# Low halves of 20 weight pieces of a decoder layer moved from GpSimd to VectorE

## The chip, the cores and the metric

One Trainium2 chip, all 8 cores. Each core computes 128 of the 1024 output rows and shares nothing with the others. The metric is the device time of the slowest core, in microseconds (us).

## The reference, cut to what matters

```
x = x + 0.5 * rms_norm(swiglu_ffn(rms_norm(x, g), ffn1_w_in, ffn1_w_out), g)      # first FFN
z = rms_norm(x, g) @ w_mix_in                                                     # q k v lr og cu gates
o = gla_chunked(q, k, v, log_a)                                                   # gated linear attention
y_gla  = (rms_norm(o) * silu(og)) @ gla_w_proj
u = causal_depthwise_conv(ua * sigmoid(ub))                                       # 31 taps
y_conv = silu(layer_norm(u)) @ conv_w_proj
x = x + rms_norm((sigmoid(ga) * y_gla + sigmoid(gb) * y_conv) @ w_mix_out, g)
x = x + 0.5 * rms_norm(swiglu_ffn(rms_norm(x, g), ffn2_w_in, ffn2_w_out), g)      # last FFN
```

Everything is float32; d_model 1024, d_ff 2816, 1024 tokens, one layer.

## The kernel before, in words

A core computes the first FFN for its window of 1024 tokens, then a state for the 7 token tiles ahead of its own, and the mixer and the last FFN for its own tile of 128 tokens. This text is about the last 250 us: the mixer from its v columns on, and the last FFN.

Float32 products are made of three passes of a faster type: each operand is a high half and a low half, and a block of 128 rows is high*high, high*low and low*high (`three`, L916 to L918). The weights of mixer and last FFN come in 73 pieces of 1 MB (`PIECES`): k, q, og, C, then v (16 to 19), ga (20 to 23), gb (24 to 27), gp (28 to 31), cp (32 to 35), mo (36 to 39), 22 of "in" (40 to 61) and 11 of "dn" (62 to 72). They go through a ring of nine slots; the load of a piece waits on SyncE's queue, in order, for the release of the piece that lay in its slot before, and a slot is released when TensorE has used it. So piece 33 (cp) waits for the end of gb 1, whose last piece lay in its slot. ScalarE copies a landed piece into `w_hi` (`hi_upto`, L1458), and then VectorE (`lo_upto`, L2161) or GpSimd (`lo`, L2582) subtracts it from the raw piece, which gives `w_lo`. The list `BY_POOL` says whose pieces are whose: 24 pieces on GpSimd (all of v and ga; 25, 27, 29, 31, 37, 39 of gb, gp and mo; 41, 44, 46, 49, 52, 54, 57, 60, 62, 65 of the last FFN).

Every engine works through its own list in order. TensorE's order here is: the products with v, each with its state product S; ga 0; the attention output O; ga 1; the channel mean of the convolution ("mean"); gb 0; its variance ("var"); transposes of the normed output (oT); gb 1; rs; gp 0, gp 1; cp 0, cp 1; the four pieces of mo with the transposes of y between them; transposes of x2; the products of "in" (0 to 10), each followed by the transpose of the hidden block before it (hT); and the blocks of "dn". VectorE's order is: levels of the attention mask and the 248 convolution taps (`taps`, L2218, four of them in flight at a time); low halves up to gb 0; the mean's subtraction (L2349), `on` (L2352), low halves of gb 1; `var_sb`; low halves of gp 0; `rs_diag` (L2362), `oT_lo`; low halves of gp 1 and cp 0; the gates; low halves of cp 1, mo and in 0 among `merge` and `merged_rest`; x2 (L2428); and in the last FFN for each j `hidden` (L2451), `hidT_lo` of the block before (L2444), and low halves up to five pieces beyond in j. GpSimd has, beside its pieces, only small root computations (`one_rstd`, `halves_rstd`, `rs_conv`).

Of the kernel before, what the change touches and what calls it, by code (L numbers as in the profile page):

```python
# [21 lines left out]
TAPS = 31  # L22
EPS = 1e-6
P = 128
KT = D // P
# [21 lines left out]
PIECES = [(name, i, half) for name, i in [("k", 0), ("q", 0), ("og", 0), ("og", 1)] for half in range(2)]  # L47
# [20 lines left out]
                          key=lambda s: max((p for p, t in enumerate(PIECE_SLOT) if t == s), default=USES[s][2])))  # L68

SPLIT = [p for p, (name, _, _) in enumerate(PIECES) if name != "C"]  # L70
BY_POOL = [p for p, (name, _, _) in enumerate(PIECES) if name in ("v", "ga") or name in ("gb", "gp", "mo") and p % 2 == 1]
BY_POOL += [p for p, (name, _, _) in enumerate(PIECES) if name in ("in", "dn") and p % 8 in (1, 4, 6) and p < len(PIECES) - 5]


def piece(name, i=0, half=0):
# [4 lines left out]
def through(name, i=0):  # L80

    return max(p for p, (n, j, _) in enumerate(PIECES) if (n, j) == (name, i))
# [174 lines left out]
def build(nc, x, ffn1_w_in, ffn1_w_out, ffn1_post_g, w_mix_in, gla_w_gate_up, gla_b_gate, gla_w_proj, conv_w_proj,  # L257
# [19 lines left out]
    with ctx:  # L277
# [58 lines left out]
        def split(name, kb, shape, hi_kb=None):  # L336

            size = 4 * shape[1] * shape[2] / 1024
            return (at(f"{name}_x", kb, shape), at(f"{name}_lo", kb, shape, FR),
                    at(f"{name}_hi", kb + size if hi_kb is None else hi_kb, shape, FR))  # L340
# [29 lines left out]
        MT_lo, MT_hi = at("MT_lo", 160, [P, KT, GATE], FR), at("MT_hi", 176, [P, KT, GATE], FR)  # L370
        on = at("on", 160, [P, HEADS, DV])
        _, oT_lo, oT_hi = split("oT", 164, [P, KT, P])
        yc = at("yc", 172, [P, 2, 512])
        _, yT_lo, yT_hi = split("yT", 176, [P, KT, P])
        x2 = at("x2", 184, [P, D])
        post_row = at("post_row", 188, [P, D])
        _, x2T_lo, x2T_hi = split("x2T", 160, [P, KT, P])
        _, hidT_lo, hidT_hi = split("hidT", 128, [P, FB, P], 168)
        rankT = at("rankT", 184, [P, TT, 2, P], FR)
# [119 lines left out]
        def evacuated(*name):  # L499

            return bank_read[BANK_OF[name]], turn(*name) + 1
# [9 lines left out]
        def lo_done(p, part=0):  # L511

            pool = sum(1 for q in BY_POOL if q <= p)
            return (piece_lo_pool, pool) if p in BY_POOL else (piece_lo, SPLIT.index(p) + 1 - pool + part)

        def hi_done(p, part=0):

            return piece_hi, SPLIT.index(p) + 1 + part
# [1190 lines left out]
        def _(dve):  # L1709
# [444 lines left out]
            def lo_upto(last):  # L2154

                for p in [q for q in SPLIT if splits[0] <= q <= last]:
                    if p not in BY_POOL:
                        s = PIECE_SLOT[p]
                        for part, c in enumerate(parts_of(p)):
                            dve.wait_ge(*hi_done(p, part))  # L2160
                            TT_(w_lo[s][:, c], raw[s][:, c], w_hi[s][:, c], ALU.subtract).then_inc(piece_lo, 1)  # L2161
                splits[0] = max(splits[0], last + 1)
# [43 lines left out]
            def taps(first, last):  # L2206

                for i in range(first, last):
                    group, step = divmod(i, 4 * TAPS)
                    w, k = step // 4, 4 * group + step % 4  # L2210
                    src = u_c[:, k, HALO - TAPS + 1 + w:HALO - TAPS + 1 + w + P]
                    tap = cw[:, KT * w + k:KT * w + k + 1]
                    if w == 0:
                        dve.wait_ge(*evacuated("C", k))
                        op = TS(conv[:, k, :], src, tap, cols[:, V_CB + k:V_CB + k + 1], ALU.mult, ALU.add)
                    else:
                        dve.wait_ge(conv_step, i - 3)
                        op = STT(conv[:, k, :], src, tap, conv[:, k, :], ALU.mult, ALU.add)  # L2218
                    op.then_inc(conv_step, 1)
# [56 lines left out]
            def select(lv):  # L2276

                dve.wait_ge(*full("LV", lv))
                if lv:
                    dve.wait_ge(*evacuated("LV", lv - 1))  # L2280
                else:
                    dve.wait_ge(a_zero, 1)
                dve.nop(nofuse=True)
                if lv == LEVELS:
                    op = dve.copy_predicated(A_sb[:, :, :], masks[:, lv:lv + 1, :].to_broadcast([P, HEADS, P]),
                                             bank("LV", lv).rearrange("p (c n) -> p c n", n=P))
                else:
                    n = 1 << lv
                    right = "p c (s a n) -> p c s a n"
                    op = dve.copy_predicated(  # L2290
                        A_sb[:, :, :].rearrange(right, a=2, n=n)[:, :, :, 1, :],
                        masks[:, lv:lv + 1, :].rearrange(right, a=2, n=n)[:, :, :, 1, :].to_broadcast([P, HEADS, P // (2 * n), n]),
                        bank("LV", lv)[:, 0:GATE // 2].rearrange("p (c s n) -> p c s n", c=HEADS, n=n))
                read(op, "LV", lv)
# [40 lines left out]
            outer_rest(7)  # L2335
            select(6)
            select(LEVELS)
            taps(151, KT * TAPS)
            lo_upto(through("gb", 0))


# [129 lines left out]
        def _(pool):  # L2471
# [86 lines left out]
            def one_rstd(src, dst, count, scale, n):  # L2558

                pool.nop(nofuse=True)  # L2560
                PS(src, src, scale, EPS, ALU.mult, ALU.add).then_inc(late_eps, 1)
                pool.wait_ge(late_eps, n)
                PT(dst, src, half_c[:, 0:count], ALU.pow).then_inc(late_rs, 1)

            def halves_rstd(column, squares, eps, n, nth):

                first, second, root = [stat[:, c:c + 1] for c in range(column, column + 3)]
                pool.wait_ge(late_sq, squares)
                pool.nop(nofuse=True)
                PS(first, first, 1.0, eps, ALU.mult, ALU.add).then_inc(late_eps, 1)  # L2570
                pool.wait_ge(late_eps, n)
                pool.wait_ge(late_sq, squares + 1)
                pool.nop(nofuse=True)
                PT(first, first, second, ALU.add).then_inc(late_sum, 1)
                pool.wait_ge(late_sum, nth)
                PT(root, first, half_c[:, 0:1], ALU.pow).then_inc(late_rs, 1)

            def lo(p):

                s = PIECE_SLOT[p]  # L2580
                pool.wait_ge(*hi_done(p))
                PT(w_lo[s][:, :], raw[s][:, :], w_hi[s][:, :], ALU.subtract).then_inc(piece_lo_pool, 1)  # L2582
# [31 lines left out]
            for pair in range(KT // 2):  # L2614
                pool.wait_ge(operand_hi, hi_count("past", pair - 1) if pair else hi_count("past0", 0))
                PT(past_lo[:, 0:OWN, pair, :, :], past_x[:, 0:OWN, pair, :, :], past_hi[pair][:, :, :, :].rearrange("p a t n -> p t a n"),
                   ALU.subtract).then_inc(operand_lo_pool, 1)
            for p in BY_POOL[0:8]:
                lo(p)
            pool.wait_ge(late_sq, HEADS)  # L2620
            one_rstd(stat[:, 16:20], stat[:, 20:24], HEADS, 1.0 / DV, 1)
            for p in BY_POOL[8:10]:
                lo(p)
            pool.wait_ge(*evacuated("var"))
            PT(rs_conv[:, :], var_sb[:, :], half_c[:, 0:1], ALU.pow).then_inc(conv_rs, 1)
            for p in BY_POOL[10:14]:
                lo(p)
            halves_rstd(24, HEADS + 1, EPS, 2, 1)
            for p in BY_POOL[14:15]:
                lo(p)  # L2630
            pool.wait_ge(late_sq, HEADS + 3)
            one_rstd(stat[:, 27:28], stat[:, 28:29], 1, 1.0 / D, 3)
            for p in BY_POOL[15:]:
                lo(p)
            halves_rstd(29, HEADS + 4, 4.0 * EPS, 4, 2)


# [39 lines left out]
```

## Time and profile before

| | us |
|---|---|
| three runs | 1100.91, 1104.65, 1119.77 (median 1104.65) |
| profiled execution, span of its slowest core (core 5) | 1113.0 |
| the same, core 0 | 1092.7 |
| TensorE busy, share of the slowest core's span | 93% |
| VectorE, ScalarE, GpSimd | 72%, 44%, 37% |

The profiled execution's own time is known only as its span; the runs are timed apart. Two of its cores (4 and 5) ran 18 to 20 us longer than the six others, at a lower granted clock and late already when the mixer begins, so the rows below are those of core 0, whose span is among the six.

### The profile page before, as it was taken

What the parts mean: (1) busy time and instruction counts of PE and PEld (TensorE: products, weight loads), DVE (VectorE), ACT (ScalarE), POOL (GpSimd) and SP (SyncE); (2) the same over time, 40 slices, a digit from 0 to 9 for tenths busy, and PEclk for the clock granted to TensorE, in tenths of its full rate; (3) what the DMA queues carried; (4) which work ended last, traced back from release to release, by engine and by line L of the source; (5) the groups of instructions that cost most, each with busy time, mean ns of one, the idle gap of its engine ahead of it and who ended that gap; (6) DMA issues with size and microseconds to landing.
All of it is one profiled execution on the core that took longest, in us unless ns stands there. A gap on an engine that the chain in (4) does not pass through costs nothing. (4 is left out here: it accounts for less than half of the span.)

```text
span 1113.0 us, 12586 instructions; the slowest of 8 cores (1089.9 to 1113.0 us)
## 1 busy us (share of the span) xinstructions
PE 1040.6 (93%) x4600; PEld 853.3 (77%) x4600; DVE 796.6 (72%) x1047; ACT 489.5 (44%) x660; POOL 411.8 (37%) x238
## 2 busy tenths in 40 slices
PE   6999999999999999899999999999896959869897
PEld 3688888888888888678888888788794857757676
DVE  5998575666656564875656687556999993987966
ACT  4543333333333332333333584449533234747664
POOL 0607555545554442000000332001543489456450
PEclk9999999999999999998888899999898888998999
DMA  8213444243435334873476771228640256699995
GB/s 247 73 68 107 110 107 117 80 123 98 109 78 142 95 102 124 258 229 91 150 242 185 229 243 56 76 73 228 154 151 1 77 189 192 214 301 294 286 327 180
DMA packets 138605, 172.68 MB, mean 155 GB/s; under 512 B 6960, under 2 KB 91312, under 8 KB 137136
## 3 DMA queue, kind: packets, MB, share of 16 engines
q1 hardware_dynamic: 138544, 171.88, 52.3%
q8 instruction: 37, 0.61, 0.2%
q14 instruction: 24, 0.20, 0.1%
HBM read 151.15 MB, written 20.71 MB: 154 GB/s over the span
## 5 line engine op out<-in xcount | busy, mean ns | idle before, releaser
L2582 POOL TENSOR_TENSOR w_lo<-raw,w_hi 128x2048 fp32r<-128x2048 f32 x24 | 140.8, 5875 | 102.1 <-ACT w_hi L1458 102.0
L2478 POOL TENSOR_TENSOR ws<-pw,ws 128x512 fp32r<-128x512 f32 x80 | 118.6, 1485 | 115.0 <-ACT ws L1292 85.0
L2161 DVE TENSOR_TENSOR w_lo<-raw,w_hi 128x2048 fp32r<-128x2048 f32 (+1 forms) x42 | 121.0, 2903 | 34.6 <-ACT w_hi L1458 34.5
L1458 ACT ACTIVATE w_hi<-raw 128x2048 fp32r<-128x2048 f32 (+1 forms) x66 | 123.2, 1890 | 38.4 <-DMA raw<-in_ffn_w_in 18.0
L2478 POOL TENSOR_TENSOR ws<-s_sum,ws 128x512 fp32r<-128x512 f32 x59 | 77.0, 1313 | 84.3 <-ACT ws L1292 84.3
L1887 DVE TENSOR_TENSOR f_l<-f_raw,f_h 128x1024 fp32r<-128x1024 f32 x55 | 70.3, 1280 | 45.5 <-ACT f_h L1449 45.4
L1449 ACT ACTIVATE f_h<-f_raw 128x1024 fp32r<-128x1024 f32 x55 | 58.2, 1059 | 86.2 <-PE PG L865 33.6
L1292 ACT ACTIVATE ws<-s_sum 128x512 fp32r<-128x512 f32 x60 | 36.6, 629 | 122.9 <-DVE s_sum L1763 72.1
L2218 DVE SCALAR_TENSOR_TENSOR conv<-u_c,cw,conv 128x128 f32<-128x128 f32 x240 | 90.3, 449 | 0.0
L1292 ACT ACTIVATE ws<-pw 128x512 fp32r<-128x512 f32 x84 | 52.5, 628 | 79.3 <-PE PU L764 77.5
L1786 DVE TENSOR_TENSOR u<-PU,u 128x512 f32<-128x512 f32 x40 | 27.6, 691 | 73.1 <-PE PU L764 73.0
L863 PE MATMUL PU<-f_h 128*128 128x512 f32 x176 | 73.4, 417 | 3.5 <-DVE f_l L1887 3.5
L2524 POOL TENSOR_SCALAR st<-st 128x1 f32<-128x1 f32 x4 | 2.0, 504 | 199.7 <-ACT junk L1250 199.7
L864 PE MATMUL PU<-f_l,f_h 128*128 128x512 f32 x176 | 73.0, 415 | 0.0
L865 PE MATMUL PU<-f_h,f_l 128*128 128x512 f32 x176 | 72.9, 414 | 0.0
L1786 DVE TENSOR_TENSOR u<-PG,u 128x512 f32<-128x512 f32 x60 | 41.4, 691 | 34.9 <-PE PG L764 31.8
L863 PE MATMUL PG<-f_h 128*128 128x512 f32 x132 | 56.5, 428 | 1.1 <-DVE f_l L1884 1.1
L865 PE MATMUL PG<-f_h,f_l 128*128 128x512 f32 x132 | 56.4, 427 | 0.0
L864 PE MATMUL PG<-f_l,f_h 128*128 128x512 f32 x132 | 56.4, 427 | 0.0
L863 PEld LDWEIGHTS PU<-f_h 128*128 128x128 f32 x176 | 36.0, 205 | 11.7 <-DVE f_l L1887 4.4
L865 PEld LDWEIGHTS PU<-f_h,f_l 128*128 128x128 f32 x176 | 36.1, 205 | 7.6
L864 PEld LDWEIGHTS PU<-f_l,f_h 128*128 128x128 f32 x176 | 36.1, 205 | 7.4
(437 smaller groups left out, 2863.7 us busy)
## 6 DMA issues: line engine op xcount, KB each, us to landing
raw<-in_ffn_w_in SPq DMA_DIRECT2D x44, 512.0 KB, 10.3
pw<-in_ffn_w_in SPq DMA_DIRECT2D x42, 512.0 KB, 8.6
raw<-in_w_mix_in SPq DMA_DIRECT2D x20, 1024.0 KB, 6.7
f_raw<-f_d SPq DMA_DIRECT2D x77, 256.0 KB, 3.3
f_raw<-in_ffn_w_out SPq DMA_DIRECT2D x66, 256.0 KB, 4.3
f_d<-s_buf SPq DMA_DIRECT2D x11, 1024.0 KB, 7.2
raw<-in_ffn_w_out SPq DMA_DIRECT2D x11, 1024.0 KB, 14.5
raw<-in_w_mix_in SPq DMA_DIRECT2D x16, 512.0 KB, 8.2
```

Source lines behind the costliest of these rows:

```text
L863: pe.matmul(dst, f_h[s][:, 0, tok], f_h[s][:, 1, :], start=first, stop=False)
L864: pe.matmul(dst, f_h[s][:, 0, tok], f_l[s][:, 1, :], start=False, stop=False)
L865: return pe.matmul(dst, f_l[s][:, 0, tok], f_h[s][:, 1, :], start=False, stop=final)
L1292: A(ws[:, SLOTS.index(slot or name), 0, :, :], form_source(name, par), ACT.Copy).then_inc(form_hi, 1)
L1449: A(f_h[s][:, :, :], f_raw[:, r, :, :], ACT.Copy).then_inc(f_hi, 1)
L1458: A(w_hi[PIECE_SLOT[p]][:, c], raw[PIECE_SLOT[p]][:, c], ACT.Copy).then_inc(piece_hi, 1)
L1786: TT_(dst[:, par, :], BANK[PRODUCTS[product][2]][par], buf[:, par, :], ALU.add).then_inc(taken, 1)
L1887: TT_(f_l[s][:, :, :], f_raw[:, r, :, :], f_h[s][:, :, :], ALU.subtract).then_inc(f_lo, 1)
L2161: TT_(w_lo[s][:, c], raw[s][:, c], w_hi[s][:, c], ALU.subtract).then_inc(piece_lo, 1)
L2218: op = STT(conv[:, k, :], src, tap, conv[:, k, :], ALU.mult, ALU.add)
L2478: PT(ws[:, i, 1, :, :], form_source(name, par), ws[:, i, 0, :, :], ALU.subtract).then_inc(form_lo, 1)
L2582: PT(w_lo[s][:, :], raw[s][:, :], w_hi[s][:, :], ALU.subtract).then_inc(piece_lo_pool, 1)
```

## The change

`BY_POOL` keeps only the four pieces of v. The 20 others are taken by `lo_upto` on VectorE, each where its turn in the order of pieces comes. One call is added: the low halves of ga 0 (20 and 21) are made after tap 180 instead of after all 248 taps. The semaphores' counts follow from the list. The loads, the high halves and the products are as they were.

```
-BY_POOL = [p for p, (name, _, _) in enumerate(PIECES) if name in ("v", "ga") or name in ("gb", "gp", "mo") and p % 2 == 1]
-BY_POOL += [p for p, (name, _, _) in enumerate(PIECES) if name in ("in", "dn") and p % 8 in (1, 4, 6) and p < len(PIECES) - 5]
+BY_POOL = [p for p, (name, _, _) in enumerate(PIECES) if name == "v"]
...
-            taps(151, KT * TAPS)
+            taps(151, 180)
+            lo_upto(through("ga", 0))
+            taps(180, KT * TAPS)
             lo_upto(through("gb", 0))
...
-            for p in BY_POOL[0:8]:
+            for p in BY_POOL:
                 lo(p)
             pool.wait_ge(late_sq, HEADS)
             one_rstd(stat[:, 16:20], stat[:, 20:24], HEADS, 1.0 / DV, 1)
-            for p in BY_POOL[8:10]:
-                lo(p)
             pool.wait_ge(*evacuated("var"))
             PT(rs_conv[:, :], var_sb[:, :], half_c[:, 0:1], ALU.pow).then_inc(conv_rs, 1)
-            for p in BY_POOL[10:14]:
-                lo(p)
             halves_rstd(24, HEADS + 1, EPS, 2, 1)
-            for p in BY_POOL[14:15]:
-                lo(p)
             pool.wait_ge(late_sq, HEADS + 3)
             one_rstd(stat[:, 27:28], stat[:, 28:29], 1, 1.0 / D, 3)
-            for p in BY_POOL[15:]:
-                lo(p)
             halves_rstd(29, HEADS + 4, 4.0 * EPS, 4, 2)
```

## Rows read from the trace of the kernel before

**Rows 1.** Cores: span and mean granted clock of each.
```profile
core 0: 1092.7 us, clock 0.968
...
core 5: 1113.0 us, clock 0.942
```

**Rows 2.** Waits, core 0, 840 to 1093 us: total, times, longest.
```profile
PE PG L916 <- POOL w_lo L2582: 15.3, 3, 14.2
...
PE PU L848 <- DVE x L2428: 7.1, 1, 7.1
...
PE PU L1200 <- DVE hidden L2451: 4.5, 3, 3.0
```

**Rows 3.** Timeline of TensorE, core 0: start, duration, then the instruction.
```profile
883.42 0.28 PE L918 MATMUL PG<-w_hi,MT_lo 128*128 128x256 f32 x1
897.94 0.77 PE L916 MATMUL PG<-w_hi,own_hi 128*128 128x512 f32 x1 [14.24 <-POOL w_lo L2582]
...
905.98 0.59 PE L1126 MATMUL PU<-v_sb,A_sb 128*128 128x256 f32 x2
...
914.88 1.95 PE L1135 MATMUL PG<-conv,ones_m 128*128 128x128 f32 x16
916.59 0.48 PE L916 MATMUL PG<-w_hi,own_hi 128*128 128x512 f32 x1
...
922.18 1.84 PE L1145 MATMUL PU<-ones_m,conv_sq 128*128 128x1 f32 x16
...
927.11 0.77 PE L916 MATMUL PG<-w_hi,own_hi 128*128 128x512 f32 x1 [2.16 <-DVE w_lo L2161]
...
934.44 0.46 PE L1152 MATMUL PU<-rs_diag,ones_m 128*128 128x128 f32 x2
```

**Rows 4.** Timeline of GpSimd, core 0.
```profile
862.06 6.02 POOL L2582 TENSOR_TENSOR w_lo<-raw,w_hi 128x2048 fp32r<-128x2048 f32 x1 [11.38 <-ACT w_hi L1458]
872.11 39.27 POOL L2582 TENSOR_TENSOR w_lo<-raw,w_hi 128x2048 fp32r<-128x2048 f32 x4 [4.03 <-ACT w_hi L1458]
```

**Rows 5.** Source line L2582, core 0: duration in ns, least/median/most.
```profile
L2582 POOL TENSOR_TENSOR w_lo<-raw,w_hi x24: 4495/4745/25686, 818.6 to 1059.7; 128x2048 fp32r<-128x2048 f32 x24
```

**Rows 6.** Timeline of VectorE, core 0.
```profile
843.56 2.71 DVE L2218 SCALAR_TENSOR_TENSOR conv<-u_c,cw,conv 128x128 f32<-128x128 f32 x10
...
865.34 28.10 DVE L2218 SCALAR_TENSOR_TENSOR conv<-u_c,cw,conv 128x128 f32<-128x128 f32 x97
...
917.19 3.16 DVE L2349 TENSOR_TENSOR conv<-conv,mean_sb 128x1024 f32<-128x1024 f32 x1
...
921.84 5.12 DVE L2161 TENSOR_TENSOR w_lo<-raw,w_hi 128x2048 fp32r<-128x2048 f32 x1
...
929.67 4.62 DVE L2362 TENSOR_SCALAR rs_diag<-ident,rs_conv 128x128 f32<-128x128 f32 x1 [0.44 <-POOL rs_conv L2625]
...
974.68 5.63 DVE L2428 SCALAR_TENSOR_TENSOR x<-m_g,stat,FACC 128x512 f32<-128x512 f32 x2 [0.17 <-POOL stat L2576]
...
1069.95 2.29 DVE L2161 TENSOR_TENSOR w_lo<-raw,w_hi 128x2048 fp32r<-128x2048 f32 x1 [0.75 <-ACT w_hi L1458]
```

**Rows 7.** Groups of VectorE, core 0, 912 to 1084 us: busy us, mean ns.
```profile
L2161 DVE TENSOR_TENSOR w_lo<-raw,w_hi 128x2048 fp32r<-128x2048 f32 x32 | 99.0, 3105 | 33.0 <-ACT w_hi L1458 32.8
```

**Rows 8.** Timeline of ScalarE, core 0.
```profile
870.12 3.71 ACT L1458 ACTIVATE w_hi<-raw 128x2048 fp32r<-128x2048 f32 x2
...
881.36 3.70 ACT L1458 ACTIVATE w_hi<-raw 128x2048 fp32r<-128x2048 f32 x2
```

**Rows 9.** Windows, core 0: length, busy PE, PEld, DVE, ACT, POOL, clock, DMA share, GB/s.
```profile
865.00:883.00 18.00, 18.00 (x120) 16.53 (x119) 18.00 (x59) 6.82 (x6) 13.97 (x2) 1.00 0.71 244
883.00:898.00 15.00, 0.76 (x7) 0.59 (x6) 10.44 (x40) 3.84 (x4) 15.00 (x2) 0.60 0.42 140
...
936.00:1072.00 136.00, 118.46 (x511) 94.07 (x510) 109.49 (x74) 88.28 (x87) 64.83 (x18) 0.95 0.98 301
...
982.00:1054.00 72.00, 66.42 (x284) 53.09 (x284) 57.84 (x41) 49.77 (x48) 41.37 (x10) 0.95 0.99 301
```

## The prediction

> **What bounds the kernel now.** I read the cores first: the slowest core's span is 1113.0, but its lateness was there before the mixer began, so I work on core 0 with 1092.7 [rows 1]. The median of the runs, 1104.65, lies 12.0 above that span; I carry these 12.0 over unchanged and subtract what core 0 gains.
>
> Next the list of waits, from the products with v to the end. The longest that names a moved instruction is TensorE's wait for GpSimd's low halves: 15.3 in three times, 14.2 of it at once [rows 2]. TensorE's timeline shows where: its last state product ends at 883.7, and ga 0 begins at 897.94 [rows 3]. GpSimd's timeline shows why: piece 20 is begun at 872.11 and is one of four that take 39.27 together [rows 4], and one low half of the whole kernel took 25.69 where the median is 4.75 [rows 5]. During just that time VectorE does 97 taps in 28.10, 0.29 each [rows 6]. Elsewhere 10 taps take 2.71, 0.27 each. So the taps lose hardly anything and the GpSimd instruction stands still until they are over.
>
> The two engines disturb each other later too, then at VectorE's cost: a low half alone takes 2.29, but the one at 921.84 takes 5.12, and `rs_diag`, an operation on 128 columns, takes 4.62 [rows 6]. Over 912 to 1084 the mean is 3.105 for 32 of them [rows 7].
>
> Last I asked what bounds the rest. From 936 to 1072 the DMA engines are busy 0.98 of the time and move 301 GB/s [rows 9]. A piece of 1.049 MB takes 3.48 at that rate; the 40 pieces from 33 on take 139, which is the length of this stretch. TensorE is busy 118.46 of those 136. So two things matter: when this stream can begin, and whether anything behind it is tighter.
>
> **The change, step by step.** Up to tap 151 nothing moves; GpSimd's last v piece runs 862.06 to 868.08 as before [rows 4].
>
> *ga 0.* From 865.3, 29 taps at 0.29 end at 873.7. The high halves of 20 and 21 are there at 873.8 [rows 8]. Two low halves at 2.29 end at 878.4, before TensorE's 883.7. Its 14.2 wait goes. A product of 24 matmuls takes 5.6 when the engine was busy (gb 0, 916.59 to 922.18) and 8.0 after the gap (ga 0, 897.94 to 905.98) [rows 3]; the granted clock averaged 0.60 in the gap and 1.00 ahead of it [rows 9]. So ga 0 ends at 883.7 + 5.6 = 889.3, 16.7 earlier. O takes 914.88 - 905.98 - 5.6 = 3.3 and ends at 892.6.
>
> *What is late next: ga 1.* Its pieces 22 and 23 wait behind the 68 taps that are left: 878.4 + 68 x 0.27 = 896.8, then 899.1 and 901.4 (with 0.29 it is 1.4 later). Their high halves are there at 885.1 [rows 8]. So TensorE has a new wait, 892.6 to 899.1, 6.5 long. I take the product after it as one after a gap, 8.0: ga 1 ends at 907.1 where it ended at 914.9, a gain of 7.8. (With 5.6 it would be 10.2.) More than half of the first gain is handed back here.
>
> *Mean, gb 0, var, oT.* Pieces 24 and 25 follow 23 on VectorE and end at 906.0, ahead of their use. From 914.88 to 922.18 are 7.3, from there to the end of oT (927.11 - 2.16 = 924.95) 2.8: new ends 914.4 and 917.2.
>
> *gb 1.* Before, it waited 2.16 for VectorE, then took 7.3 (927.11 to 934.44). VectorE's path from the mean's end (916.8) to the low half of 26 (926.96) is 10.1. In it are the subtraction at 3.16 and that low half at 5.12, both beside GpSimd. Alone the low half is 2.29, and the subtraction, half as many columns, some 1.2 (an estimate, half of 2.29): 10.1 - 2.8 - 2.0 = 5.3. Piece 27 is added, 2.3. From the new mean's end, 909.0, this gives 916.6, ahead of 917.2. The wait goes, gb 1 is warm at 5.6 and ends at 922.8: **11.6 earlier** than 934.4. The bounds of this term are the two unknowns: 14.0 if ga 1 isn't cold, and 5.8 if VectorE's durations don't shrink (third rival).
>
> *rs.* `var_sb` is done about 916.7, the low halves of 28 and 29 (29 is new here) at 921.3, then `rs_diag`. TensorE wants it at 922.8, so 29 is hidden by gb 1; without that cover it costs 2.3.
>
> *The stream.* Pieces 33 and 34 may load when gb 1 has ended, so the stream begins 11.6 earlier. The slots of 35 to 47 come free with gp, cp and mo, which also come earlier, so it stays full. Two pieces now stand ahead of `merged_rest` on VectorE, 37 and 39, and hold back mo by up to 2 x 2.3. Against this, x2 took 5.63 beside GpSimd [rows 6] for two operations on 512 columns; at a quarter of 2.29 each, 1.2, this is 4.4 less. TensorE waits for exactly this, 7.1 [rows 2]. These two about cancel, and both lie beside the stream, which has landed pieces in hand there. The stream's end therefore moves by 11.6.
>
> *The end.* In the last FFN VectorE has two low halves per j, 4.6, where the stream brings two pieces in 7.0: it keeps up. Of GpSimd's three waits two are left, 1.1 together; I count half of it, 0.6, as lying on the path in "dn", where nothing but TensorE is left. **Sum: -11.6 - 0.6 = -12.2, so 1104.65 - 12.2 = 1092.4.**
>
> *The skill against the rows.* The low half of piece 20 began while the taps were being issued, and took 25.69 [rows 5]. The Trainium skill (SBUF — State Buffer, "SBUF: two separate sides") says that a VectorE operation with two SBUF inputs and a GpSimd one that reads SBUF exclude each other, and that the first to start keeps the port for the whole instruction. By that, piece 20 would have held the port from 872.11 and been ready at 876.9, with no wait of 14.2 for the change to remove and a gain of a few us at most. The row is what happened, so the sum stands on the row. `rs_diag` at 4.62 is the case in which the page's order does hold.
>
> **The rivals.** *The stream is no limit.* The DMA engines read as busy when they have work queued; the true limit might be slots, that is TensorE. Then in 0 begins 11.6 + 4.4 - 2.3 = 13.7 earlier, and TensorE's idle time in 982 to 1054, 5.6 [rows 9], goes too: -19.3, 1085.4. For it: the rate changes from stretch to stretch. Against it: a share of 0.98 to 0.99 without a hole. Beside it: the Trainium skill (HBM Reference, "Specifications (TRN2)") gives about 358 GB/s to a core, by which 301 is not the ceiling; I give that 15 in 100.
>
> *VectorE's long instructions are not GpSimd's doing* (the subtraction over a broadcast row is long by itself, say). Then 3.16 and 5.12 stay, 27 is ready at 909.0 + 10.1 + 2.3 = 921.4, gb 1 is cold again and ends at 928.7: -5.7, 1098.9. For it: no row shows the subtraction alone. Against it: 2.29 against 5.12 for the same instruction.
>
> *The wait only moves.* If the remaining taps are slower and 23 comes as late as GpSimd made it (872.11 + 39.27 = 911.4), nothing is gained at ga 1, and the rest is worth 1 or 2: 1103. Against it: 97 taps went at 0.29 even with GpSimd pushing.
>
> *Slower.* VectorE works in order. Before, about half of the pieces were waited for on GpSimd's queue; now each low half in the last FFN waits for its landing with the next `hidden` queued behind it, and behind `hidden` the transpose hT and the next bank on TensorE. It decides when a step of VectorE passes the stream's 7.0; with low halves at 3.105 the two are 6.2 and `hidden` with `hidT_lo` makes it about even, at 2.29 it is far off. Priced by the longest wait of hT for `hidden`, 3.0 [rows 2], in each of 11 steps less the 4.5 there now: +28.5 - 12.2 = +16, 1121.
>
> **How the numbers follow.** Forecast 0.57, stream no limit 0.15, durations stay 0.18, wait only moves 0.05, slower 0.05. The time is the forecast's, 1092.4. The range takes in the first three, 1085 to 1100. About 2%, 22, is what a measurement of this kernel can tell from no change. Faster than 1082.6 takes the stream rival with ga 1 warm as well: 0.05. Slower than 1126.7 is only the upper part of the last rival: 0.03. Within: 0.92.
>
> **What would show it.** Right: ga 0 starts right behind the last state product, and a wait of about 6.5 stands ahead of ga 1, for VectorE; all low halves on VectorE read 2.3; `rs_diag` well under 1, x2 under 2; gb 1 ends 11 to 12 earlier against the state product; the DMA share stays near 1 from there to the last pieces, at some 300 GB/s. Wrong: low halves still above 3, holes in the DMA share, hT waiting for `hidden` in most steps, or a rate well above 301.

## The result, and the profile after

The changed kernel takes 0.9892 of the time of the kernel before, with a 95% interval of 0.9867 to 0.9917: 1104.65 x 0.0108 = 11.9 us, where 12.2 were forecast. The medians of all six runs of each are 1099.63 and 1112.21, 12.6 apart. The ratio leaves out the runs that one die's lower clock made longer; in the experiments below cores 4 to 7 have that clock and set the time in nearly all runs, of the kernel before too, so medians are compared there only within one call, and timelines and spans are read on cores 0 to 3, without the five runs in which these cores had it themselves.

In the profiled execution core 0 has a span of 1080.4 where it had 1092.7 [rows 1]: 12.3 less. Its timeline of TensorE, the change (start, duration, instruction), against [rows 3]:

```profile
883.42 0.28 PE L917 MATMUL PG<-w_hi,MT_lo 128*128 128x256 f32 x1
883.54 0.40 PE L915 MATMUL PG<-w_hi,own_hi 128*128 128x512 f32 x1
...
889.01 0.38 PE L1125 MATMUL PU<-v_sb,A_sb 128*128 128x256 f32 x1
...
899.99 0.77 PE L915 MATMUL PU<-w_hi,own_hi 128*128 128x512 f32 x1 [7.36 <-DVE w_lo L2160]
...
907.10 1.95 PE L1134 MATMUL PG<-conv,ones_m 128*128 128x128 f32 x16
908.81 0.48 PE L915 MATMUL PG<-w_hi,own_hi 128*128 128x512 f32 x1
...
914.37 0.28 PE L1144 MATMUL PU<-ones_m,conv_sq 128*128 128x1 f32 x2
...
916.89 0.47 PE L915 MATMUL PG<-w_hi,own_hi 128*128 128x512 f32 x1
...
922.22 0.39 PE L917 MATMUL PG<-w_hi,own_lo 128*128 128x512 f32 x1
...
948.78 0.79 PE L915 MATMUL PG<-w_hi,yT_hi 128*128 128x512 f32 x1 [3.67 <-DVE yT_lo L2406]
...
1074.38 0.39 PE L917 MATMUL PG<-w_hi,hidT_lo 128*128 128x512 f32 x1
```

ga 0 now follows the last state product without a gap (883.5, was 897.9). A new wait of 7.36 stands ahead of ga 1 (7.4 on core 1 too; 1.4 and 1.3 on cores 2 and 3, whose last state products end 2.8 and 6.2 later). gb 1 begins without a wait and ends at 922.6, was 934.4. From there to TensorE's last matmul it is 1074.8 - 922.6 = 152.2. Before, the last matmul ended at 1086.9, 152.5 after gb 1:

```profile
1086.54 0.39 PE L918 MATMUL PG<-w_hi,hidT_lo 128*128 128x512 f32 x1
```

So all of the gain is made between the last state product and the end of gb 1 (50.7, now 38.9), and none behind it.

VectorE of the change, core 0, against [rows 6]:

```profile
865.14 10.24 DVE L2217 SCALAR_TENSOR_TENSOR conv<-u_c,cw,conv 128x128 f32<-128x128 f32 x29
875.30 4.48 DVE L2160 TENSOR_TENSOR w_lo<-raw,w_hi 128x2048 fp32r<-128x2048 f32 x2
879.70 17.93 DVE L2217 SCALAR_TENSOR_TENSOR conv<-u_c,cw,conv 128x128 f32<-128x128 f32 x68
897.56 8.88 DVE L2160 TENSOR_TENSOR w_lo<-raw,w_hi 128x2048 fp32r<-128x2048 f32 x4
...
909.41 1.23 DVE L2350 TENSOR_TENSOR conv<-conv,mean_sb 128x1024 f32<-128x1024 f32 x1
...
921.51 0.29 DVE L2363 TENSOR_SCALAR rs_diag<-ident,rs_conv 128x128 f32<-128x128 f32 x1 [0.44 <-POOL rs_conv L2624]
...
964.85 1.41 DVE L2429 SCALAR_TENSOR_TENSOR x<-m_g,stat,FACC 128x512 f32<-128x512 f32 x2 [0.26 <-POOL stat L2577]
```

Everything that was long beside GpSimd is short: the subtraction 1.23 (was 3.16), `rs_diag` 0.29 (4.62), x2 1.41 (5.63). The groups of VectorE, 900 to 1072, say the same of the low halves, 2.287 on the mean where it was 3.105 [rows 7]:

```profile
L2160 DVE TENSOR_TENSOR w_lo<-raw,w_hi 128x2048 fp32r<-128x2048 f32 x49 | 110.8, 2287 | 12.4 <-ACT w_hi L1457 12.2
```

TensorE's waits of the change, core 0, 860 to 1081 (total, times, longest), against [rows 2], and a window of the load stream, against [rows 9]:

```profile
PE PU L1199 <- DVE hidden L2452: 9.7, 9, 1.7
PE PU L915 <- DVE w_lo L2160: 7.4, 1, 7.4
PE PG L915 <- DVE yT_lo L2406: 3.7, 1, 3.7
PE PU L847 <- DVE x L2429: 2.6, 1, 2.6
```
```profile
924.00:1060.00 136.00, 118.93 (x512) 94.60 (x512) 108.13 (x85) 88.27 (x87) 2.25 (x5) 0.96 0.98 299
```

The transposes hT wait for `hidden` nine times where it was three, and x2 costs 2.6 where it cost 7.1. The DMA engines are as busy as before in a window that lies 12 earlier, 0.98, at 299 GB/s for 301.

### The profile page after: what moved, and what is told of

It reads as the page before. It is cut to its first block and busy times, and to the rows that moved or that the text cites. A ratio compares the mean times of both kernels' runs of the same rounds, so it can differ in the third digit from the quotient of the medians.

```text
span 1089.3 us, 12586 instructions; the slowest of 8 cores (1073.7 to 1089.3 us)
## 1 busy us (share of the span) xinstructions
PE 1042.3 (96%) x4600; PEld 857.0 (79%) x4600; DVE 798.4 (73%) x1067; ACT 489.7 (45%) x660; POOL 304.1 (28%) x218
## 5 line engine op out<-in xcount | busy, mean ns | idle before, releaser
L2160 DVE TENSOR_TENSOR w_lo<-raw,w_hi 128x2048 fp32r<-128x2048 f32 (+1 forms) x62 | 137.8, 2254 | 17.8 <-ACT w_hi L1457 17.5
L1886 DVE TENSOR_TENSOR f_l<-f_raw,f_h 128x1024 fp32r<-128x1024 f32 x55 | 67.3, 1231 | 22.8 <-ACT f_h L1448 22.8
L862 PE MATMUL PU<-f_h 128*128 128x512 f32 x176 | 69.9, 397 | 5.3 <-DVE f_l L1886 5.3
L863 PE MATMUL PU<-f_l,f_h 128*128 128x512 f32 x176 | 69.2, 393 | 0.0
L864 PE MATMUL PU<-f_h,f_l 128*128 128x512 f32 x176 | 69.0, 392 | 0.0
L862 PE MATMUL PG<-f_h 128*128 128x512 f32 x132 | 51.6, 391 | 2.4 <-DVE f_l L1883 2.3
L863 PE MATMUL PG<-f_l,f_h 128*128 128x512 f32 x132 | 51.4, 389 | 0.0
L864 PE MATMUL PG<-f_h,f_l 128*128 128x512 f32 x132 | 51.4, 389 | 0.0
L862 PEld LDWEIGHTS PU<-f_h 128*128 128x128 f32 x176 | 33.3, 189 | 13.9 <-DVE f_l L1886 7.0
L915 PE MATMUL PU<-w_hi,x2T_hi 128*128 128x512 f32 x88 | 39.8, 452 | 1.0 <-DVE x2T_lo L2433 1.0
```

The lines of the kernel that those rows point to most:

```text
L862: pe.matmul(dst, f_h[s][:, 0, tok], f_h[s][:, 1, :], start=first, stop=False)
L863: pe.matmul(dst, f_h[s][:, 0, tok], f_l[s][:, 1, :], start=False, stop=False)
L864: return pe.matmul(dst, f_l[s][:, 0, tok], f_h[s][:, 1, :], start=False, stop=final)
L915: pe.matmul(dst, lhs[0], rhs[0], start=first, stop=False, skip_group_check=shared)
L1886: TT_(f_l[s][:, :, :], f_raw[:, r, :, :], f_h[s][:, :, :], ALU.subtract).then_inc(f_lo, 1)
```

## Experiments

The theory: the time follows the end of gb 1, since the load stream begins there and is full until the last FFN's pieces are in. Its rivals: the gain, or part of it, is VectorE freed from GpSimd wherever they met; and the last FFN has a bound of its own, VectorE holding `hidden` behind low halves.

Two figures are read from TensorE's timeline of each profiled execution: from the end of the last state product to the end of gb 1, and from there to the last matmul, in the mean of cores 0 to 3 (for the change on core 0, above: 38.9 and 152.2). The last two columns are the spans of cores 0 to 3, in the mean of these cores and of the runs, for the kernel and for the one before in the same call.

| kernel | state product to gb 1 | gb 1 to the end | median, us | before, same call | span, cores 0 to 3 | before's |
|---|---|---|---|---|---|---|
| before | 50.9 | 152.0 | | | | |
| change | 38.3 | 152.6 | | | | |
| e1_no_split | 45.1 | 154.0 | 1123.42 | 1128.60 | 1090.3 | 1094.1 |
| e2_mixer_only | 38.2 | 154.0 | 1119.16 | 1128.60 | 1085.4 | 1094.1 |
| e3_last_ffn_only | 48.6 | 153.4 | 1127.91 | 1128.60 | 1092.9 | 1094.1 |
| e4_ga1_early | 33.9 | 153.2 | 1110.72 | 1128.60 | 1079.4 | 1094.1 |
| e8_change | 39.0 | 153.4 | 1125.82 | 1135.16 | 1082.5 | 1094.0 |
| e9_ga1_early | 36.3 | 153.1 | 1118.50 | 1135.16 | 1079.1 | 1094.0 |
| e5_more_load | 38.6 | 159.9 | 1132.84 | 1135.16 | 1089.0 | 1094.0 |
| e6_ahead4 | 38.3 | 155.5 | 1125.78 | 1135.16 | 1085.8 | 1094.0 |
| e10_ga1_early | 33.7 | 154.3 | 1109.77 | 1125.49 | 1078.2 | 1093.6 |
| e7_taps_pause (one round) | 49.2 | 155.0 | 1180.80 | 1175.49 | 1094.5 | 1096.7 |

The two stretches scatter by 2 to 3 between executions: the kernel with the early ga 1 reads 33.7 to 36.3, and e3, whose mixer is that of before, 48.6 for 50.9. The mean span of one run scatters by up to about 2 (standard deviation), so a mean of five to nine runs is good to about 1.

**e1_no_split.** The low halves of ga 0 go behind all the taps again:

```
-            taps(151, 180)
-            lo_upto(through("ga", 0))
-            taps(180, KT * TAPS)
+            taps(151, KT * TAPS)
```

> All 20 pieces on VectorE as in the change, but the low halves of ga 0 only after all 248 taps. Theory (the end moves by what the end of gb 1 moves, since the load stream begins there and is full from then on): piece 20 is ready about 895.7, ga 0 runs cold to 903.7, O to 907.0, ga 1 warm to 912.6, gb 1 ends about 928.4 on core 0: 6 earlier than before, so about 6 us faster than before and 6 slower than the change. Rival (the freed port alone gives the gain, the place of two low halves gives nothing): as the change, about 12 faster than before.

Measured: 5.2 faster than before, and the stretch to gb 1 is 5.8 shorter, as the theory has it; the spans of cores 0 to 3 are 3.8 shorter. ga 0 waits 10.47 on core 0 and runs cold, ga 1 follows warm:

```profile
891.73 0.77 PE L915 MATMUL PG<-w_hi,own_hi 128*128 128x512 f32 x1 [10.47 <-DVE w_lo L2160]
```

So the other engine alone is worth 4 to 6 us, and the place of two low halves the rest of the change's 12: in the stretch to gb 1, 45.1 - 38.3 = 6.8.

**e2_mixer_only** and **e3_last_ffn_only.** The list is cut in two, and GpSimd's calls of `lo` follow it:

```
 BY_POOL = [... if name == "v"]
+BY_POOL += [... if name in ("in", "dn") and p % 8 in (1, 4, 6) ...]                # e2
...
 BY_POOL = [... if name in ("v", "ga") or name in ("gb", "gp", "mo") and p % 2 == 1]
-BY_POOL += [... if name in ("in", "dn") and p % 8 in (1, 4, 6) ...]                # e3
```

> The mixer's pieces as in the change, the ten pieces of the last FFN back on GpSimd. Theory: gb 1 ends 11.8 earlier as in the change, x2 and the low halves of the last FFN are long again (x2 above 5, low halves above 3) beside a full stream: 11 to 12 us faster than before. Rival (part of the gain is VectorE freed from GpSimd in the last FFN): only 5 to 8 faster than before.

> Only the ten pieces of the last FFN on VectorE, the mixer as before. Theory: gb 1 ends as before, the load stream is full, so 0 to 1 us faster than before, although VectorE's low halves read 2.3 there and x2 1.4. Rival: 4 to 7 faster.

Measured: 9.4 and 0.7 faster; the spans of cores 0 to 3 are 8.7 and 1.2 shorter. e3 is near the theory's 0 to 1 and far from the rival's 4 to 7. e2 lies between the two expectations: its median gains as much as the change's in another call (e8_change, 9.3), its spans gain 8.7 where the change's gain 11.5. So up to some 3 us of the gain may still be VectorE freed in the last FFN, and these runs don't settle it. They do bound it: from gb 1 to the end e2 takes 154.0 and e3 153.4, although VectorE is slow there in one and fast in the other. The groups of VectorE in the last stretch, first e2 (957 to 1072), then e3 (970 to 1084), core 0:

```profile
L2161 DVE TENSOR_TENSOR w_lo<-raw,w_hi 128x2048 fp32r<-128x2048 f32 x21 | 63.3, 3029 | 11.9 <-ACT w_hi L1458 11.8
L2430 DVE SCALAR_TENSOR_TENSOR x<-m_g,stat,FACC 128x512 f32<-128x512 f32 x2 | 5.6, 2857 | 0.3 <-POOL stat L2578 0.3
```
```profile
L2160 DVE TENSOR_TENSOR w_lo<-raw,w_hi 128x2048 fp32r<-128x2048 f32 x32 | 74.9, 2360 | 9.5 <-ACT w_hi L1457 9.2
...
L2427 DVE SCALAR_TENSOR_TENSOR x<-m_g,stat,FACC 128x512 f32<-128x512 f32 x2 | 1.4, 738 | 0.0
```

Low halves at 3.03 or 2.36 and x2 at 5.6 or 1.4 make no difference behind gb 1 that stands out of the scatter.

**e4_ga1_early, e9_ga1_early, e10_ga1_early.** One kernel in three calls. The new wait ahead of ga 1 is taken away:

```
             taps(151, 180)
             lo_upto(through("ga", 0))
-            taps(180, KT * TAPS)
+            taps(180, 208)
+            lo_upto(through("ga", 1))
+            taps(208, KT * TAPS)
             lo_upto(through("gb", 0))
```

> As the change, but the low halves of ga 1 (22, 23) are made after tap 208 instead of after all 248 taps. Theory: 23 is ready about 891.8, ga 1 follows O at once and ends about 898.3, the taps end about 902.4 and the mean waits for them some 4; gb 1 ends 3 to 4.5 earlier than in the change, the stream begins as much earlier, and the time is 3 to 4.5 below the change's, 15 to 16.5 below before's. Rival (the last FFN has a bound of its own, such as VectorE holding hidden behind low halves): no faster than the change.

> The low halves of ga 1 after tap 208, once more beside the change. Theory (the end follows the end of gb 1): the end of gb 1 against the last state product is 33 to 36 where the change has 39, the time from there to the end stays at 152, and the time is 3 to 6 us below the change's. Rival (a bound inside the last FFN): the time from gb 1 to the end grows by what gb 1 gained, and the time is the change's.

> The low halves of ga 1 after tap 208, a third time, on another chip, for a ratio against the kernel before with runs that are alike. Theory: 0.984 to 0.986, 15 to 17 us. Rival (no faster than the change): 0.989.

> The changed kernel once more, beside the three that follow on the same chip, so that they can be set against it. Theory and rivals alike: a ratio to the kernel before of about 0.989, 12 us.

Measured: 1110.72 against 1128.60, 1118.50 against 1135.16, 1109.77 against 1125.49: 0.984, 0.985 and 0.986 of before. The change beside the second of them took 1125.82, which is 0.992 of before and not the 0.989 expected; the early ga 1 is 7.3 below it. On cores 0 to 3 the change gains 11.5, near the 12 expected, and the early ga 1 3.4 more (1082.5 and 1079.1), as the theory has it; the medians, which the other cores set, differ from that. The waits of e4 on core 0, 866 to 1092:

```profile
PE PU L1199 <- DVE hidden L2454: 10.2, 8, 2.1
PE PU L847 <- DVE x L2431: 2.7, 1, 2.7
...
PE PG L1134 <- DVE conv L2217: 0.2, 1, 0.2
```

No wait for a low half of more than 0.2 is left ahead of gb 1, and the mean waits 0.2 for the taps where I had put 4; on cores 1 and 3 it was 2.3. The stretch to gb 1 is 33.9, 4.4 less than the change's (in e9 36.3, 2.7 less than that of e8_change); behind it the 153 stand. This is the fastest version of the study.

**e5_more_load.** Loads into memory that nothing reads are added to the pieces of the last FFN; nothing else is touched:

```
...
+                    if i >= 3:
+                        n = 2 * (i - 3) + half
+                        if n >= 4:
+                            sp.wait_ge(extra_in[n % 4], 16 + 16 * (n // 4))
+                        sp.dma_start(extra[n % 4][:, :], w2v[:, 4 * half, i * DV:(i + 1) * DV]).then_inc(extra_in[n % 4], 16)
```

> The change, with 16 loads of 128 KB added to the loads of the last FFN's pieces from in 3 on, into memory that nothing reads: 2.1 MB. Theory (the load stream is the bound from piece 33 to the last in piece): at 301 GB/s the last in piece lands 7.0 later and the time is 6 to 7 us above the change's. Rival (TensorE, or VectorE with hidden behind the low halves, is the bound, and the stream has slack): 0 to 2 above the change's.

Measured: 1132.84, 7.0 above the change in the same call; from gb 1 to the end 159.9 against 153.4, 6.5 more, and the spans of cores 0 to 3 are 6.5 longer too. Its window on core 0, and the added loads in the list of DMA issues:

```profile
924.00:1060.00 136.00, 118.12 (x471) 93.55 (x469) 100.07 (x85) 82.99 (x84) 3.11 (x5) 0.88 0.96 288
```
```profile
extra<-in_ffn_w_in SPq DMA_DIRECT2D x16, 128.0 KB, 9.3
```

2.1 MB at 301 GB/s is 7.0. The waits of SyncE's queue on core 0 name no added load, so these did not hold the others up by the wait in the edit. The stream has next to no slack: of 7.0 added to it, 6.5 come out at the end.

**e6_ahead4.** VectorE looks one piece less ahead:

```
-                lo_upto(through("in", j) + 5)
+                lo_upto(through("in", j) + 4)
```

> The change, with VectorE's low halves in the last FFN made up to four pieces beyond in j instead of five, so that one landing less stands ahead of the next hidden. Theory (TensorE's waits of hT for hidden, 9.7 in nine times, lie inside waits for the stream): the waits change, the time doesn't, within 1 us of the change's. Rival (hidden queued behind a landing costs time): 3 to 8 us below the change's.

Measured: 1125.78 against the change's 1125.82. The waits of core 0, 860 to 1090:

```profile
PE PU L915 <- issue: 7.2, 5, 2.1
...
PE PU L1199 <- DVE hidden L2452: 2.0, 1, 2.0
```

The wait of hT for `hidden` nearly goes, 2.0 in one for 9.4 in eight of e8_change, and nothing is gained. In its place the products of "in" wait 7.2 in five for nothing that the profile names (`issue`). The stretch to the end reads 155.5 for 153.4, and the spans of cores 0 to 3 are 3.3 longer than the change's. So the rival's 3 to 8 us below is out, and the result fits waits that lie inside the time in which TensorE would wait for the stream; what the shorter look ahead itself costs is left open.

**e7_taps_pause.** Before's list, GpSimd keeps all 24, and VectorE stands still for it once:

```
-            taps(151, KT * TAPS)
+            taps(151, 180)
+            dve.wait_ge(*lo_done(piece("ga", 0, 1)))
+            taps(180, KT * TAPS)
```

> The kernel before, all 24 pieces on GpSimd, with one wait added on VectorE: after tap 180 it waits until GpSimd has made both low halves of ga 0. Theory (the taps starve GpSimd): piece 20 takes 4.5 to 5 instead of 25.7, ga 0 follows the last state product at once; then 22 and 23 are starved by the 68 taps that are left, one of them takes 20 or more, ga 1 waits some 12 for them, and gb 1 ends only about 2 earlier than before: 1 to 3 us faster than before. So it takes VectorE's speed at 22 and 23, and not only the place of the taps, to get the 12. Rival (which engine does it is of no account, only the split of the taps is): 10 to 12 faster than before.

Measured in one round: 1180.80 against 1175.49, which says only that it isn't 10 faster; on cores 0 to 3 the spans are 2.2 shorter, as the theory has it, and the stretch to gb 1 is 1.7 shorter than before's. The way there was another than I had written. GpSimd, then VectorE, then the mean on TensorE, all core 0:

```profile
872.94 12.22 POOL L2584 TENSOR_TENSOR w_lo<-raw,w_hi 128x2048 fp32r<-128x2048 f32 x2 [4.29 <-ACT w_hi L1458]
885.57 9.25 POOL L2584 TENSOR_TENSOR w_lo<-raw,w_hi 128x2048 fp32r<-128x2048 f32 x2 [0.41 <-ACT w_hi L1458]
```
```profile
885.20 26.59 DVE L2218 SCALAR_TENSOR_TENSOR conv<-u_c,cw,conv 128x128 f32<-128x128 f32 x68 [9.05 <-POOL w_lo L2584]
```
```profile
911.93 1.41 PE L1135 MATMUL PG<-conv,ones_m 128*128 128x128 f32 x5 [9.46 <-DVE conv L2218]
```

Piece 20 isn't starved any more. But 22 and 23, begun 0.4 after the taps went on, weren't either: they took 9.25 together, and the 68 taps took 26.59 where they take 17.93 alone. The bill of 9 moved to the taps, and the mean waited 9.46 for them.

## Why the prediction was right or wrong

*Where it was wrong: the base.* The step that failed is the first, "I carry these 12.0 over unchanged", and with it the upper end of the range. The 12.0 was the median of three runs less core 0's span in another execution, and no such constant exists: in the six runs of the change the time lay 1.9, 10.8, 13.5, 16.2, 20.4 and 36.6 above core 0's span. Above the span of the slowest core it lay only 1.7 to 1.9, in each of them. The rest is the distance from core 0 to whichever core is slowest, which changes from run to run. So the base moved: the median of all runs of the kernel before came out at 1112.21 when three more were taken, 7.6 above the 1104.65 from which I subtracted, and 1112.21 x 0.9892 = 1100.2 lies just above a range that ended at 1100. The gain was sized rightly, and it is known better than I wrote: the ratio to 0.25%, where I gave 2% as what a measurement can tell, so it is clear of no change. A range on such a kernel has to be made for the ratio, and the base's scatter added.

*The sum of core 0*, term by term:

| step | forecast | measured |
|---|---|---|
| ga 0 ends | 889.3 | 889.2 |
| wait ahead of ga 1 | 6.5 | 7.36 |
| ga 1 after it | 8.0 | 7.3 |
| gb 0 ends | 914.4 | 914.5 |
| gb 1 ends | 922.8 | 922.6 |
| gb 1's end to the last matmul | 0.6 less | 0.3 less |
| sum | 12.2 | 12.3 (span) |

That 12.3 comes so close to 12.2 is partly luck, as two misses cancel in it. The 29 taps took 10.24 and not 8.4: GpSimd's last v piece ran beside the first three until 867.9, and these took 3.40. So the wait is 0.9 longer. The trace of the kernel before had this too, where I read 97 taps at 0.29 and "hardly anything" lost; three stood beside that piece, and the other 94 went at 0.26:

```profile
865.34 3.41 DVE L2218 SCALAR_TENSOR_TENSOR conv<-u_c,cw,conv 128x128 f32<-128x128 f32 x3
```

And ga 1 was less cold than ga 0 had been, 7.3 for 8.0; gb 1 before had taken 7.3 after its wait [rows 3], and I priced from the other row. With the wait taken away (e4, e9), 2.7 to 4.4 of it show at gb 1.

*VectorE's durations* shrank as the estimates had it (the subtraction 1.23 for 1.2, x2 1.41 for 1.2), which rules out the rival in which they stay.

*What I had priced at nothing:* GpSimd's small computations. In the change one on 4 columns takes 12.63, where it took 0.19 in the kernel before with VectorE idle, and `rs_conv` takes 4.72, where it took 2.52. VectorE works without a gap while they stand. `rs_diag` waits 0.44 for the second, as before. Here gb 1 covers both; in e4 TensorE waits 1.0 for `rs_diag`. GpSimd, change, core 0:

```profile
893.86 12.63 POOL L2562 TENSOR_SCALAR stat<-stat 128x4 f32<-128x4 f32 x1 [25.99 <-ACT junk_t L1633]
...
916.76 4.72 POOL L2624 TENSOR_TENSOR rs_conv<-var_sb,half_c 128x1 f32<-128x1 f32 x1 [9.15 <-DVE var_sb L2359]
```

*mo and x2.* x2's wait shrank by 4.5, 7.1 to 2.6, as I had said. That the low halves ahead of `merged_rest` hold mo back is not shown: the wait for `yT_lo` is 3.7 on core 0 of the change, but 0 to 1.5 on cores 0 to 3 of the same kernel in e8_change, and 3.7 on core 3 of the kernel before.

*The stream as the bound* is shown by e5, and by the 152.0 to 155.5 behind gb 1 in all kernels but e5, while the stretch ahead of it goes from 33.7 to 50.9. The rival in which it is no limit is out: TensorE's idle time in the last FFN didn't go, 17.1 of the window's 136 us where it was 17.5 [rows 9]. The DMA engines are busy 0.98 at 299 GB/s, and in e5, with more to load, the same window moves 288. The Trainium skill (HBM Reference, "Specifications (TRN2)") gives a core some 358 GB/s; over this window the traces stay below it.

*hT waiting for `hidden` in most steps* was my sign of the slower rival. The sign came, nine times for 9.7, and the cost didn't: e6 takes most of these waits away and nothing is gained. It was a bad sign, as it can't be told from a wait that stands inside another.

*The wait only moves*, my rival at 0.05, holds in part: 7.36 of the 14.24 came back at ga 1. But 11.8 were left at gb 1, where that rival leaves 1 or 2.

## What to carry to other kernels

Follow a gain to the place where the next bound begins, and count it there: here 16.7 at ga 0 were 11.8 at gb 1, and from there a full load stream passed on just that. Before moving work to a faster engine, look at where in that engine's order it lands: two low halves in the right place among the taps were worth some 7 us, and two more another 3 to 4. Test a bound by adding to it: 2.1 MB of useless loads told more than any share of busy time.

## What the runs showed of the hardware that I had not expected

Which engine pays when VectorE and GpSimd meet isn't settled by who starts. `rs_diag` took 4.62 beside a low half of GpSimd in the kernel before, and the 68 taps of e7 took 26.59 beside two. The Trainium skill (SBUF — State Buffer, "Who interferes with whom") says that whoever issues first gets the shared ports for its whole instruction and the other blocks. These two cases agree. Against it, a GpSimd instruction can stand for as long as VectorE has instructions in a row: 25.69 behind 97 taps [rows 5], and in the change 12.63 on 4 columns, which ended at 906.5, when the four low halves behind the taps had ended too. In e7 GpSimd got in 0.4 after the taps had gone on, in the kernel before it didn't when they had run for 7. What decides between the two was not tried.

The second product after a gap isn't always as cold as the first measured: ga 1 took 7.3 after a gap of 7.4, ga 0 8.0 after 14.2 (before) and gb 1 7.3 after only 2.2 (before), against 5.6 and 5.7 without a gap. The granted clock of core 0 of the change in 864 to 888 was 1.00, the upper of the two levels, and 0.57 on the mean of 896 to 904.
